# A streaming conformer layer on eight cores: four negations and two squares of ScalarE placed later in its order

### What is the reference?

```
z = rmsnorm(x, g_mix) @ w_in
q, k, v, u = jnp.split(z, [ATTN_WIDTH, 2 * ATTN_WIDTH, 3 * ATTN_WIDTH], axis=-1)
...
s = jnp.einsum('bnqhd,bnkhd->bnhqk', q, kb) * (HEAD_DIM ** -0.5) + bias     # 8 heads x 64, band of 9 chunks of 64
p = jax.nn.softmax(s, axis=-1)
o_attn = jnp.einsum('bnhqk,bnkhd->bnqhd', p, vb)
o_conv = silu(layernorm(depthwise_conv31(a * sigmoid(g)), ln_g, ln_b))
x = x + concat([o_attn, o_conv], axis=-1) @ w_out
x = x + (silu(h @ w_gate) * (h @ w_up)) @ w_down        # h = rmsnorm(x, g_ffn)
y = rmsnorm(x, g_final)
```

### Which lines change?

In the loop of the first four pairs of turns, ScalarE's negation of one unit stood between the copies of the pair's two turns; it now stands behind the exponentials of the next pair. In the later part, the copy of turn 11 now comes ahead of two of the norm's squares and of the sample's small copies of run 14. No instruction is added or removed; the other engines' programs are as they were.

```diff
@@ -1165,11 +1165,11 @@
                     take_high(0)
                 pack_high(AHEAD + 2 * k)
                 copy_turned(2 * k)
-                negate(NEGATE_AT[k])
                 copy_turned(2 * k + 1)
                 pack_high(AHEAD + 2 * k + 1)
                 exponential(2 * k + 2)
                 exponential(2 * k + 3)
+                negate(NEGATE_AT[k])
                 pack_sample(AHEAD + 2 * k)
                 pack_sample(AHEAD + 2 * k + 1)
             take_high(1)
@@ -1182,10 +1182,10 @@
             ln_square(1)
             pack_high(14)
             copy_turned(10)
+            copy_turned(11)
             ln_square(2)
             ln_square(3)
             pack_sample(14)
-            copy_turned(11)
             pack_high(15)
             highs(W_OUT + 2, W_OUT + 3)
             pack_sample(15)
```

### What does the profiler show before the change?

How to read it: one execution, slowest core, us unless ns; L and a number is a source line. 1 busy time by engine, 2 the same in 40 slices (tenths; PEclk the granted TensorE clock), 3 DMA queues, 4 the chain that set the end, 5 groups by cost and what they waited for, 6 DMA issues and landing times.

```text
span 393.6 us, 7190 instructions; the slowest of 8 cores (390.4 to 393.6 us)
## 1 busy us (share of the span) xinstructions
PE 377.4 (96%) x2910; PEld 356.2 (90%) x2910; DVE 230.7 (59%) x452; ACT 217.7 (55%) x366; POOL 101.2 (26%) x75
## 2 busy tenths in 40 slices
PE   8999999999899998799999999999999999999993
PEld 7799877899789895579999999999999999999992
DVE  4779994997776776623955454454354453443433
ACT  4495676855455556563885454555555455454431
POOL 1001201222010022100025433433443443344420
PEclk9999999999899999789999999999999999999997
DMA  7997689884977659503845555555555556656612
GB/s 176 319 295 229 194 104 269 243 208 114 267 184 202 205 159 293 97 17 127 264 162 199 161 203 173 184 191 169 200 169 189 187 174 200 206 201 198 201 52 108
DMA packets 23512, 73.73 MB, mean 187 GB/s; under 512 B 3476, under 2 KB 4116, under 8 KB 23352
## 3 DMA queue, kind: packets, MB, share of 16 engines
q1 hardware_dynamic: 19160, 58.06, 46.3%
q0 software_dynamic: 4032, 14.68, 16.5%
q10 hardware_dynamic: 288, 0.53, 0.4%
HBM read 71.07 MB, written 2.45 MB: 187 GB/s over the span
## 4 chain that ended last, share of the span: by engine, by line
PE 73%; DMA 11%; DVE 9%; ACT 3%; issue 2%; SPq 1%; POOL 0%; DVEq 0%
PE s_psum L578 10%; PE s_psum L579 10%; PE s_psum L586 10%; DMA w_hi<-w_units 9%; PE a_psum L578 6%; PE a_psum L579 6%; PE a_psum L586 6%; PE c_psum L578 5%; PE c_psum L579 5%; PE c_psum L586 5%; DVE y L1338 4%; PE c_psum L795 3%; DMA w_raw<-w_units 3%; DVE y L1360 2%; PE s_psum L778 2%
## 5 line engine op out<-in xcount | busy, mean ns | idle before, releaser
L968 ACT ACTIVATE w_hi<-w_raw 128x1024 fp32r<-128x1024 f32 x81 | 85.8, 1061 | 48.2 <-DMA w_raw<-w_units 47.9
L504 POOL TENSOR_TENSOR w_lo<-w_raw,w_hi 128x1024 fp32r<-128x1024 f32 x32 | 76.9, 2403 | 137.7 <-ACT w_hi L968 137.7
L1291 DVE TENSOR_TENSOR w_lo<-w_raw,w_hi 128x1024 fp32r<-128x1024 f32 x49 | 60.1, 1226 | 32.3 <-ACT w_hi L968 31.9
L578 PE MATMUL s_psum<-f_hi,w_hi 128*128 128x260 f32 x168 | 41.3, 283 | 0.0
L579 PE MATMUL s_psum<-f_lo,w_hi 128*128 128x260 f32 x168 | 41.3, 283 | 0.0
L1338 DVE SCALAR_TENSOR_TENSOR y<-u,cst,y 128x256 f32<-128x256 f32 x80 | 33.5, 480 | 0.4
L579 PEld LDWEIGHTS s_psum<-f_lo,w_hi 128*128 128x128 f32 x168 | 31.7, 189 | 0.0
L578 PEld LDWEIGHTS s_psum<-f_hi,w_hi 128*128 128x128 f32 x168 | 31.5, 188 | 0.0
L523 POOL DMA_DIRECT2D w_lo<-w_units x14 | 12.8, 911 | 72.2 <-ACT w_lo L973 60.5
L586 PE MATMUL s_psum<-f_hi,w_lo 128*128 128x260 f32 x168 | 23.5, 282 | 0.0
L515 POOL DMA_DIRECT2D w_hi<-w_units x14 | 10.3, 734 | 47.9 <-PE a_psum L586 36.1
(11 more groups left out here) (297 smaller groups left out, 1021.5 us busy)
## 6 DMA issues: line engine op xcount, KB each, us to landing
w_raw<-w_units SPq DMA_DIRECT2D x81, 512.0 KB, 4.5
w_hi<-w_units POOLq DMA_DIRECT2D x14, 512.0 KB, 8.8
w_lo<-w_units POOLq DMA_DIRECT2D x14, 512.0 KB, 7.7
comb<-band_bias SPq DMA_DIRECT2D x14, 320.0 KB, 7.7
xh<-x_h SPq DMA_DIRECT2D x4, 482.0 KB, 8.0
xt_halo<-x_t SPq DMA_DIRECT2D x1, 1536.0 KB, 10.9
cache<-cache_kT SPq DMA_DIRECT2D x1, 1024.0 KB, 7.2
cache<-cache_v SPq DMA_DIRECT2D x1, 1024.0 KB, 14.0
```

The costliest lines, as they stand in the source:

```text
L504: pool.tensor_tensor(w_lo[:, n % SLOTS, :], w_raw[:, n % SLOTS, :], w_hi[:, n % SLOTS, :].bitcast(F32), ALU.subtract).then_inc(lo_done["po ...
L578: pe.matmul(out, wh, hi(k), start=start and k == kts[0], stop=False)
L968: act.activation(w_hi[:, n % SLOTS, :], w_raw[:, n % SLOTS, :], ACT.Copy).then_inc(hi_done, 1)
L1291: dve.tensor_tensor(w_lo[:, n % SLOTS, :], w_raw[:, n % SLOTS, :], w_hi[:, n % SLOTS, :].bitcast(F32), ALU.subtract).then_inc(lo_done["dve ...
```

### What were the times without the change?

| what | before |
|---|---|
| time, median of 3 | 397.66 us (396.67 to 397.88) |
| profiled execution | 395.41 us; span 393.6 us (core 7; cores 390.4 to 393.6) |
| TensorE matmul busy | 377.4 us (96% of the span) |
| VectorE, ScalarE, GpSimd busy | 230.7, 217.7, 101.2 us |
| chain that ended last | PE 73%, DMA 11%, DVE 9%, ACT 3% |
| granted TensorE clock, mean of a core | 0.980 to 0.988 |
| low half's accumulating DMA | 14 of 512 KB, median 7.7 us from issue to landing |
| high half's casting DMA | 14 of 512 KB, median 8.8 us |
| negations of ScalarE (line 973) | 12, median 1.048 us, at 44.6 to 130.2 us of the span |

### What did the forecast say?

Between 96 and 153 us TensorE was taken to set the pace, so only ScalarE instructions it waits for count. 1.86 + 1.6 + 0.5 - 0.2 = 3.8 us off 397.66 gave 393.9 us, range 392.9 to 395.8.

### Faster or slower?

Change in run time: -1.1%.

The changed kernel took 392.86 us (median of 5 executions, 392.23 us the fastest) where the kernel before took 397.66 us: 4.8 us less, a ratio of 0.9889 (95% interval 0.9863 to 0.9916). On the chip of the experiments the same two kernels took 393.12 us and 396.41 us, 0.9927 (0.99 to 0.9953). By their medians the two comparisons give a gain of 4.8 and 3.3 us; the forecast was 3.8 us less, 393.9 us, in a range of 392.9 to 395.8 us, and the first median lies at the very edge of that range.

A forecast was written before the change was run, and what follows sets the result against it.

The forecast's parts named there:

- The main cause: At 102 us ScalarE's wait for unit 18's transfer and negation delayed turn 1's copy, leaving TensorE idle: minus 1.86 us.
- The second place: Later, weigh(2)'s 0.64 us wait for turn 11's copy goes if the norm's variance is in time: 0.5 us counted.
- That the saved time lasts to the end: What follows is paced by TensorE and its loads by unit_done, so the 3.8 us gain should last.
- The clock dip: Reduced granted clock over four 1 us stretches behind the 102 us gap, expected to go with it: 1.6 us counted.
- the first gap: TensorE's idle time near 102 us, waiting for turn 1's copy: 1.86 us, expected to go.
- The small losses: Small waits around the second pair of outputs, taken off the gain: 0.2 us.
- The feared rival: Later negations delay GpSimd's queue and unit 19's transfer; TensorE waits 4 us: about 399 us; slower by over 0.3%: 0.03.
- run 12: Part of the kernel's own work, no follow-up; its low part needs unit 19's transfer near 128 us, forecast near 124.

### Why was the prediction right, and where only by luck?

**The main cause.** The forecast said that TensorE paid for a transfer that ScalarE waited for, and that was right. ScalarE works in program order, and its negation of weight unit 18 stood in front of the copy of turn 1, while it still waited for the casting transfer of that unit (2.40 us on core 7, the slowest, 1.59 us on core 0). TensorE needed the copy for its next scores and stood idle 0.50 to 1.86 us, by core. With the negations alone moved behind the exponentials, that gap was gone on all cores and the kernel took 393.85 us beside 396.11 us before. With a negation of equal length, but of a unit that had landed, left in the same place, there was no gap either; it came up later, in front of the next unit whose transfer was late. So the cause is the wait for the transfer, in front of a copy that TensorE needs, and not the negation's 1.05 us of work. The forecast counted 1.86 us for this gap; that is core 7's, and the mean of the eight cores was 0.94 us. The PSUM page of the Trainium skill ("PSUM — Partial Sum Buffer", Engine vs sequencer instructions) says that "ScalarE/VectorE/GpSimdE queues are strict FIFO"; by that rule, the trace agrees: on core 7 the transposes had ended at 101.1 us and their copy began at 103.14 us, behind the negation.

**The second place** is the wait of 0.64 us in which TensorE's product with v, weigh(2), stood for ScalarE's copy of turn 11. It was forecast to give 0.5 us, if the norm's variance, whose squares now come later, was still in time. It was: the last addition ended 0.15 us before TensorE took it up, and the wait of 0.64 us went on all cores. As the mean over all cores, the changed kernel is 0.50 us below the one with the negations alone moved.

**That the saved time lasts to the end** was right: with ScalarE made to repeat a copy in the same place, so that TensorE waited 1.50 us at 102 us on every core, the mean of the cores rose by 1.50 us (95% interval 1.15 to 1.90).

**The clock dip** is where the reasoning was weaker than its result. The forecast counted 1.6 us for a stretch at half clock behind the gap, and took it to go with the gap. Where the dip occurs, that size is about right: 1.55 us, from cores of one execution with and without it, and some 1.5 us on core 7 before. But it was read from core 7 alone and taken as part of the change, and only this one of eight cores had it before. A gap of 1.74 us on one core of the kernel with only the later copy moved, and one of 1.50 us on all cores, brought no dip; one of 2.24 us brought it on three cores of eight. So the gain differs by core: between turn 0's copy (98 us) and weigh(2) (146 us) it was 4.17 us on core 7, 1.3 us on core 6, 1.92 us on average. Over many executions the mean of the cores fell by 1.82 us, not by 3.8 us.

**Why the sum still came out.** The terms that were mis-sized are the first gap and the dip: the forecast took core 7's for both, 1.86 and 1.6 us, where the mean core had 0.94 us and, with one dip among eight cores, about 0.2 us. That the sum of one unlucky core came near the measured time is in part luck. In the profiled execution before, core 2 had no dip behind its gap of 0.67 us and still had a span of 393.4 us beside core 7's 393.6 us: between 150 and 190 us its mean granted clock was 0.87, core 7's 0.91. An estimate from these rows: with each core's own difference between turn 0's copy and weigh(2) taken off its span, core 2 would be the slowest at 391.9 us, and the slowest core would gain 1.7 us, not 3.8.

What the metric gained beyond the mean is a smaller spread. The slowest core's span was 2.95 us above the mean before and 1.98 us after; with a stall that held TensorE for 2.24 us, which brought dips back, it was 2.99 us. The fall of 0.97 us has a 95% interval of 0.1 to 1.7 us. Mean and distance together fell by 2.8 us on the chip of the experiments, 3.3 us by the medians of the whole time, and 4.8 us by the medians of the first measurement. How much of the spread was this dip is not shown. The gaps of the executions that were not profiled are not on record, but the clocks are: a core's mean granted clock was 0.979 or less on 41 of 392 cores before (49 executions, in 20 of which the slowest core was such a one) and on 2 of 80 after. Low means became rarer, then, but they count no dips: core 7's mean was 0.980 with its dip. Nor does a dip in this place alone make a core the slowest: with the stall of 2.24 us, core 7 had the dip and the shortest span of all, 390.9 us. Between 150 and 190 us its mean granted clock was 0.96, while cores 0 and 1, which had the dip too and spans of 395.7 and 393.0 us, had 0.87. So the clock differs by core in that later place as well, in the kernel before and in the changed one (0.87 to 0.91 in both first profiles).

**The small losses** that the forecast took off (0.2 us around the second pair of outputs) did not show: from turn 0's copy to weigh(2) seven cores gained their two waits and 0.14 or 0.15 us more, and no core waits in between now.

**The feared rival**, that the later negations hold up GpSimd's queue until unit 19's accumulating transfer comes too late, did not occur either. On core 0 it is now issued at 114.97 us instead of 109.31 us, 5.0 us later counted from turn 0's copy, and on core 7 at 114.90 instead of 112.77 us; run 12's low part began on core 0 at 127.58 us, and no core waited for it.

### What carries over to other kernels?

An engine with a strict order should not wait for a transfer in front of work that the pacing engine needs; look in its timeline for an idle time that a DMA ended, with the instruction that the pacing engine waited for close behind it. Here moving the instructions that wait was enough, and the 1.05 us that one of them takes cost nothing where the engine still had 0.43 us of idle time behind it. When the metric is the slowest of several cores, read the same stretch on all of them before sizing a gain: a wait that depends on a transfer differs by core (here 0.50 to 1.86 us), and removing it took 1.8 us off the mean of the cores and about 1 us off the slowest core's distance from it.

### What did the runs show of the hardware?

- The same transfer landed at different times on the eight cores of one execution, so that TensorE's wait behind it was 0.50 to 1.86 us long; without it the stretch of 46.5 us repeated to 0.01 us on every core.
- TensorE's granted clock fell from 1.00 to 0.50 (2.4 to 1.2 GHz) after a gap of 2.24 us on three cores and stayed at 1.00 on five, with the same instructions and the same gap; after 1.50 us it stayed on all eight, and after gaps of 0.50 to 1.86 us it fell on one core, behind the longest. Where it fell, it did so 0.9 to 1.8 us after the matmuls had gone on (by the clock of the stretches), and the fall cost 1.55 us. The Trainium skill ("TensorE: Matmul & The Clock Gate", Part 1: The HAM clock gate) says of a kernel's start that the monitor behind the clock runs free of the kernel and that the same kernel can see a different phase of it each time. The trace agrees in that dips came on 3 of 8 cores behind the same gap; the phase itself shows in no run.
